# Constant products on TensorE in the map steps without a memory tile

### What does this kernel compute?

```python
h = h + hybrid_mixer(rmsnorm(h, attn_norm[l]), ...)      # 6 MLA, 6 differential (two maps each), 4 block-sparse heads
h = h + memory_cross_attention(rmsnorm(h, cross_norm[l]), rmsnorm(mem, mem_norm[l]), wq, wkv, wo)
h = h + squared_relu_mlp(rmsnorm(h, mlp_norm[l]), w1, w2)

# one attention map of the mixer, 22 in a layer:
s = einsum('bhqd,bhkd->bhqk', q, k) * scale + bias       # 256 x 256, causal
p = softmax(where(causal, s, NEG))
o = einsum('bhqk,bhkd->bhqd', p, v)

# the memory's keys and values, which depend on no map:
kv = rmsnorm(mem, mem_norm[l]) @ wkv                     # 256 x 1024 @ 1024 x 2048
```

### What was edited?

In the steps behind the last memory piece and before the last map, 14 to 21, TensorE does three constant products (128x128 by 128x128, fp32) into bank 6 behind the transposes. The wait for the two copies of banks 6 and 7, which stood behind the loop, moves to step 14, ahead of the first of these products.

```diff
                             last = pe.transpose(PS[:, 2 + i % 2, c * P:(c + 1) * P], sc[:, i % 3, c * P:(c + 1) * P], ident[:, :])
                         last.then_inc(prob_turned, 1)
+                    if step == max(KV_PIECES) + 1:
+                        me.wait(kv_free, 2)
+                    if max(KV_PIECES) < step < N_MAPS:
+                        idle_work(3, 6)
                     pieces = KV_PIECES.get(step, 0)
                     if pieces:
                         if done == 8:
                             me.wait(kv_free, 2)
                         memory_pieces(1 + done // 8, range(done % 8, done % 8 + pieces), 6)
                         done += pieces
-                me.wait(kv_free, 2)
                 me.wait(score_read, 2)
                 me.wait(pv_read, 2)
```

### Where does the old version spend its time?

One profiled execution on the slowest core, in us unless ns is written; L12 is line 12 of the kernel. 1 busy time (PEld: TensorE's weight loads), 2 busy tenths in 40 slices (PEclk: granted clock), 3 DMA queues, 4 the chain that ended last, 5 costly groups with the idle time before them and its releaser, 6 DMA issues.

```text
span 2285.0 us, 31988 instructions
## 1 busy us (share of the span) xinstructions
PE 2058.2 (90%) x12575; PEld 1518.1 (66%) x12575; DVE 887.2 (39%) x1853; ACT 718.6 (31%) x1183; POOL 81.4 (4%) x100
## 2 busy tenths in 40 slices
PE   8899888888899999888888579999999999999998
PEld 8875443444388764444444279678989897788896
DVE  5951111111175541111111266564545565555443
ACT  5321111000144311011000155544545554445553
POOL 3900000000000000000000000000000000000000
PEclk9999999999999999899998789889999998799999
DMA  8059999999962269999999645124565462144552
GB/s 292 31 221 388 421 422 422 422 422 421 418 230 92 97 240 422 422 422 421 422 422 422 251 148 162 59 93 136 160 192 182 131 197 66 55 139 138 190 180 101
DMA packets 147043, 575.44 MB, mean 252 GB/s; under 512 B 12626, under 2 KB 24860, under 8 KB 97788
## 3 DMA queue, kind: packets, MB, share of 16 engines
q1 hardware_dynamic: 144732, 566.75, 64.9%
q0 software_dynamic: 2208, 7.28, 1.1%
HBM read 572.93 MB, written 1.05 MB: 251 GB/s over the span
## 4 chain that ended last, share of the span: by engine, by line
PE 59%; DMA 20%; DVE 8%; SPq 5%; ACT 3%; issue 3%; ACTq 0%; DVEq 0%; POOL 0%; PEldq 0%
PE PS L660 57%; DMA raw_more<-in_expert_w_up_dram 10%; DMA raw<-in_expert_w_up_dram 9%; SPq L524 4%; DVE gb L1643 2%; DVE w_lo L1524 1%; PE PS L775 1%; ACT w_hi L1170 1%; SPq L487 1%; PE PS L1086 1%; ACT sc L1176 1%; DVE sc L2097 0%; SPq L469 0%; PE PS L895 0%; DMA raw<-in_even_w_in_dram 0%
## 5 line engine op out<-in xcount | busy, mean ns | idle before, releaser
L1524 DVE TENSOR_TENSOR w_lo<-raw,w_hi 128x1024 fp32r<-128x1024 f32 (+3 forms) x324 | 376.8, 1178 | 286.8 <-ACT w_hi L1170 284.2
L1170 ACT ACTIVATE w_hi<-raw 128x1024 fp32r<-128x1024 f32 (+3 forms) x324 | 324.5, 1018 | 312.1 <-PE PS L660 259.8
L660 PE MATMUL PS<-ah,w_hi 128*128 128x256 f32 x1088 | 308.9, 284 | 6.7 <-DVE w_lo L1524 4.4
L660 PE MATMUL PS<-al,w_hi 128*128 128x256 f32 x1088 | 307.8, 283 | 0.0
L660 PE MATMUL PS<-ah,w_lo 128*128 128x256 f32 x1088 | 307.8, 283 | 0.0
L660 PEld LDWEIGHTS PS<-ah,w_hi 128*128 128x128 f32 x1088 | 208.7, 192 | 8.6 <-DVE w_lo L1524 4.9
L660 PEld LDWEIGHTS PS<-al,w_hi 128*128 128x128 f32 x1088 | 208.8, 192 | 0.2
L660 PEld LDWEIGHTS PS<-ah,w_lo 128*128 128x128 f32 x1088 | 208.8, 192 | 0.0
L660 PE MATMUL PS<-raw,xe 128*32 128x512 f32 x1024 | 136.3, 646 | 46.1 <-DMA raw<-in_expert_w_up_dram 44.4
L660 PE MATMUL PS<-raw_more,xe 128*32 128x512 f32 x1024 | 133.4, 634 | 41.4 <-DMA raw_more<-in_expert_w_up_dram 41.4
L1787 DVE COPY back<-PS 128x256 f32<-128x256 f32 x64 | 27.1, 423 | 351.1 <-PE PS L896 351.1
(11 more groups left out here) (344 smaller groups left out, 2917.3 us busy)
## 6 DMA issues: line engine op xcount, KB each, us to landing
raw<-in_expert_w_up_dram SPq DMA_DIRECT2D x128, 1024.0 KB, 25.9
raw_more<-in_expert_w_up_dram SPq DMA_DIRECT2D x128, 1024.0 KB, 25.9
raw<-in_expert_w_down_dram SPq DMA_DIRECT2D x64, 1024.0 KB, 22.0
raw_more<-in_expert_w_down_dram SPq DMA_DIRECT2D x64, 1024.0 KB, 22.4
raw<-in_mlp_w_dram SPq DMA_DIRECT2D x128, 512.0 KB, 4.2
raw<-in_cross_wkv_dram SPq DMA_DIRECT2D x32, 512.0 KB, 4.5
raw<-in_odd_w_qkv_dram SPq DMA_DIRECT2D x24, 512.0 KB, 8.2
raw<-in_even_w_in_dram SPq DMA_DIRECT2D x20, 512.0 KB, 10.9
```

The lines of the kernel that those rows point to most:

```text
L660: return pe.matmul(outp, lhsT, rhs, start=start, stop=stop, skip_group_check=True)
L1170: act.activation(tile_view(w_hi, d % CNV, d), tile_view(raw, slots[n], d), ACT.Copy).then_inc(hi_ready, 1)
L1524: dve.tensor_tensor(tile_view(w_lo, d % CNV, d), tile_view(raw, slots[n], d), tile_view(w_hi, d % CNV, d), ALU.subtract).then_inc(lo_ready, 1)
```

### How long did it take before?

| what | value |
|---|---|
| runs, median (lowest to highest) | 2286.31 us (2285.23 to 2287.39) |
| the profiled execution: its own time / its span | 2286.83 us / 2285.0 us |
| TensorE busy, share of the span | 2058.2 us, 90% |
| VectorE busy | 887.2 us, 39% |
| ScalarE busy | 718.6 us, 31% |
| mean granted clock of TensorE | 0.934 |
| transposes of probabilities (line 1086), both layers | 132, from 1424.0 to 1975.6 us |

### What was predicted before the run?

TensorE, never idle at the lower clock from step 15, was taken to bound the kernel where the change acts; 16 x 1.34 = 21 us of added products gave 2307 us. It predicted 2306 us, range 2266 to 2309.

### What happened to the run time?

New time over old: 0.9933, so faster.

The changed kernel took 2272.01 us (median of 4 runs, 2266.73 to 2276.22) against 2286.82 us for the kernel before (4 runs, 2285.23 to 2287.39): a ratio of 0.9933, 95% interval 0.9916 to 0.9951. The prediction was 2306 us and slower; the kernel became faster by 0.7%. The stated range, 2266 to 2309 us, holds the result only because it reached over to the other side. The profiled execution took 2276.22 us, with a span of 2274.5 us and a mean granted clock of 0.956; the one before had 2285.0 us and 0.934.

A forecast was written before the change was run, and what follows sets the result against it.

The forecast's parts named there:

- the other side: Map steps: products hold or win back the clock, steps take 2.50 us, about 2264 us; chance 0.33 of over 0.2% faster.
- The place of the pause: Step 14: the 1.94 us pause lies ahead of the first added product and stays; clock falls at about 1474 us.
- The moved wait: Step 14: the added wait for the copies of banks 6 and 7 should be met already, having only moved forward.
- No recovery once the level is lost: Steps after the fall: the mix with added products is too thin; full clock returns only in dense work behind the maps.
- The price of the products: Steps 14 to 21, two layers: three products cost 0.67 us at full clock, 1.34 us at the lower level.

### Why was the prediction wrong?

**The main cause of the gain.** The constant products kept TensorE's clock at its upper level (1.00, 2.4 GHz) through the map steps 14 to 21. In the kernel before it had fallen to 0.50 (1.2 GHz) behind a pause in step 15. A step fell from 3.68 to 2.67 us although it had more work, and the stretch from step 14's scores to the wide product behind the maps fell from 40.13 and 40.33 us to 34.16 and 34.08 us in the two layers. With the wait for the bank copies moved and no products the kernel took 2284.78 us against 2285.81, so the wait's place is not the cause.

**The place of the pause: the step that failed.** The prediction held that the pause of 1.94 us lies ahead of the first added product and so cannot be bridged. It read the scores behind the pause as those of step 15. Counted from the last memory products, which are step 13's, they are step 16's, and the pause lies inside step 15, in front of its value products. The first three products come in step 14, ahead of it. With them, the 1.94 us became 0.66 and 0.56 us with products between, and the clock stayed up. With products in steps 15 to 21 and none in step 14, the pause was 2.15 us, the clock fell, and the kernel took 2293.57 us against 2285.81. That is the case closest to what the prediction described, and it is slower, though by 7.8 us and not by 20.

**The moved wait, put at nothing: a second miss.** The prediction held that the copies of banks 6 and 7 would be done by step 14, as the wait only moved forward. TensorE waited for them there, 0.66 us in layer 0 and 0.46 us in layer 1 of the first trace. It was right behind such a wait of 0.66 us that one execution of the changed kernel lost the clock.

**No recovery once the level is lost: right for most of the steps.** The prediction said that scores, values, transposes and three products a step are too thin to win the level back before the dense work behind the maps. In one execution of the changed kernel layer 1 lost it in step 14 and ran all steps to 21 at half speed; it came back in step 22, and the stretch took 48.32 us. With products only behind the whole pause, layer 0 had the level back in step 21, after about 27 us, and layer 1 not before the wide product. So the mix could win it back, but too late to pay. The Trainium skill, TensorE: Matmul & The Clock Gate, section "What's actually happening", says that "the default state is throttled, and activity releases the throttle". The trace shows that hardly ever being idle was not enough here: the engine was busy 45.44 of those 48.32 us, at a mean clock of 0.57.

**The price of the products: right for a step, too high for a layer.** Three were put at 0.67 us at the full clock and 1.34 at the lower level. The row that this rests on gives slightly more (3.06 us for thirteen are 0.235 each, 0.71 for three), but the time from a step's transposes to the next scores rose from 0.43 to 1.10 us with them, which is 0.67. At the lower level a step with them took 4.97 us against 3.68 without, 1.29 us. Eight such steps would make 10.3 us a layer. The layer that ran them all at the lower level took only 8.0 us more in its stretch than the kernel before (48.32 against 40.33).

**The other side, given a third of the chances, had the mechanism and about twice the traced gain.** It came to 11 us a layer and 2264 us; 4.8 and 5.1 us a layer were traced. It put a step at the full clock at 2.50 us, and 2.67 were measured, since a step's own work took 2.00 us there (1467.94 to 1469.94 in the trace before) and not half of 3.68. What it missed besides, in layer 0: steps 14 and 15 take 0.88 us more, the stretch behind step 21's scores saves 1.77 us and not 3, and the first wide products now lose 1.2 us at the lower clock.

**What stays open.** In the two traces compared here the spans differ by 10.5 us. The stretches from step 14 give 12.2 us of it, and the wide products take 2.4 back. The rest is what the change does not touch. Part of that is another fall of the clock, behind step 5: from the first transposes to step 14's scores the traces have 43.8 us (mean clock 0.96) and 49.4 us (0.83) in the two layers before, and 46.5 us (0.89) and 43.75 us (0.96) after, 3.0 us less in sum. All other parts together took 2.3 us more. The time behind step 5 differs between executions of one kernel: layer 1 of the changed kernel took 43.75 us there in one and 46.55 in another. The change is seen to save 9.9 us in these traces. The changed kernel was measured three times, and its median lay 14.8, 14.9 and 8.6 us below that of the kernel before. How much of each such falls, and layers that lose the clock in spite of the products, make up was not settled.

### What carries over to other kernels?

In this kernel constant work for the clock paid only with some of it ahead of the pause that lost it: in step 14 and all later steps it gained 9 to 15 us in the medians, in step 14 alone 6.7 us, and in the later steps alone it cost 7.8 us. Before pricing such a change, count the steps from an instruction whose step is known from the code, here the last memory product, and not from where the durations change. And a TensorE that is busy without a break may be running at half speed (5.00 of 5.00 us busy at a clock of 0.50, from 1475 to 1480 us in the kernel before). The durations of equal instructions (0.92 and 1.65 us for the same scores) show it, its busy share does not.

### What was not expected of the hardware?

- The clock's fall was not tied to one long pause. Before, one of 1.94 us lost it. With the wait moved and no products, pauses of 0.66 and 1.42 us with scores between lost it too. With products in step 14 only, it held over pauses of 0.44 and 0.56 us in steps 14 and 15 and was lost around another of 0.44 us in step 17.
- The same program at the same place held the level in two traced executions, with pauses of 0.46 and 0.44 us ahead of the first added products of layer 1, and lost it in a third, with 0.66 us. That the longer pause did it is not shown: in two other traced layers, one of the changed kernel and one of the kernel with products in layer 1 alone, TensorE waited 0.66 us there as well, these products took 0.94 us and the level held. In the layer that lost it they took 1.53 us. The Trainium skill, TensorE: Matmul & The Clock Gate, section "What's actually happening", calls the ramp at a kernel's start "run-variable", since the gate's counting does not start with the kernel. The traces show a like variation for a fall in the middle of one, with 34 us or 48 us for the same stretch; that it has the same reason is not shown.
- Full speed lost is expensive for a loop of small products: 14 us between two executions of one layer, against the 6 us by which a layer with products that work beats the kernel before in this stretch.
